# RWKV chunk inverse as two compact 64 x 64 blocks on TensorE tiles of 64 rows and 64 columns

### What is the reference?

```python
RW_HD, RW_HEADS, SEQ, DEPTH, CHUNK = 64, 8, 256, 2, 128

def _rwkv7_scan(r, lw, k, v, kk, a, s0):
    def step(s, inp):
        r_t, lw_t, k_t, v_t, kk_t, a_t = inp
        sa = jnp.einsum('bhk,bhkv->bhv', kk_t, s)
        s = (jnp.exp(lw_t)[..., None] * s
             - (kk_t * a_t)[..., None] * sa[..., None, :]
             + k_t[..., None] * v_t[..., None, :])
        return s, jnp.einsum('bhk,bhkv->bhv', r_t, s)
    ...
```

### What does the change do?

The levels of the inverse up to blocks of 64 touch only the two diagonal 64 x 64 blocks of a head's matrix. `ym`, `lm`, `lmk` (the masked part), `tm` and the masks now hold those two blocks one above the other, as 128 partitions x 64 columns per head. Levels 0 to 4 run each product and each transpose as two tiles, upper rows into upper PSUM partitions and lower rows into lower ones, issued in turn; `xm` is 32 columns wide per head where it was 64. The transposes become fp32 matmuls with an identity of 64. Level 5, which joins the two blocks, works on the block below the diagonal, kept in a tile of its own (`lmx`), and on upper partitions of PSUM alone; VectorE spreads the lower block to its place in the full matrix and clears what it leaves. `lm` is taken from PSUM in three copies of 64 partitions instead of one of 128.

```diff
--- before.py
+++ after.py
@@ -77,8 +77,9 @@
     strict, incl = (p < q), (p <= q)
     neg = np.where(incl, 0.0, -1e30)
     first = ((p // 2 == q // 2) & (p < q))
-    levels = [((p // (2 * n) == q // (2 * n)) & (p % (2 * n) >= n) & (q % (2 * n) < n)) for n in (1, 2, 4, 8, 16, 32, 64)]
-    masks = np.concatenate([strict, incl, first, incl, neg] + levels, 1).astype(f)
+    levels = [((p // (2 * n) == q // (2 * n)) & (p % (2 * n) >= n) & (q % (2 * n) < n)) for n in (1, 2, 4, 8, 16, 32)]
+    diagonal = lambda m: np.concatenate([m[0:64, 0:64], m[64:128, 64:128]], 0)
+    masks = np.concatenate([strict, incl, neg] + [diagonal(m) for m in [first] + levels], 1).astype(f)
 
     inv = (f(10000.0) ** (-np.arange(32, dtype=f) / f(32))).astype(f)
     pos = np.concatenate([np.arange(SEQ), np.full(NS, PAST)]).astype(f)
@@ -139,7 +140,10 @@
     prm0 = put("params_ln0", [128, 32])
     base = put("base_tables", [128, 4, 128])
     ident2 = put("ident2", [128, 64])
-    masks = put("masks", [128, 12, 128])
+    masks = put("masks", [128, 3 * 128 + 7 * 64])
+    strict_incl, incl, neg = masks[:, 0:256], masks[:, 128:256], masks[:, 256:384]
+    dmask = lambda i: masks[:, 384 + 64 * i:448 + 64 * i]
+    upper, lower = slice(0, 64), slice(64, 128)
     gam = put("gammas", [128, 2 * AP_])
     sel = put("selectors", [RW_HEADS, AH + 4, 128])
     sums = put("sum_selectors", [128, AH * AH + AP_ * AH + 4 * RW_HEADS + NS])
@@ -220,12 +224,13 @@
     mq = at("rw_mq", Z, [128, RW_HEADS, 2, CH])
     tok = at("rw_tok", Z + 8192, [128, 3, RW_W])
     zst = at("rw_state", Z + 8192 + 6144, [128, 4, 64])
-    tm = at("rw_t", P_I, [128, RW_HEADS, CH])
+    tm = at("rw_t", P_I, [128, RW_HEADS, CH // 2])
     ym = at("rw_tT", P_I + 4096, [128, RW_HEADS, CH])
     xm = at("rw_x", P_I + 8192, [128, RW_HEADS, CH // 2])
-    lm = at("rw_l", P_I + 12288, [128, RW_HEADS, CH])
+    lm = at("rw_l", P_I + 12288, [128, RW_HEADS, CH // 2])
+    lmx = at("rw_l_below", P_I + 14336, [128, RW_HEADS, CH // 2])
     qb = at("rw_qb", O_H, [128, RW_HEADS, CH])
-    lmk = at("rw_lmask", O_H + 10 * BLK, [128, RW_HEADS, CH])
+    lmk = at("rw_lmask", O_H + 10 * BLK, [128, RW_HEADS, CH // 2])
     wsb = at("rw_w", O_H + 10 * BLK + 4096, [128, RW_W])
     usb = at("rw_u", P_RET + KB * BLK, [128, RW_W])
     yt = at("rw_y", O_L, [128, 4, T])
@@ -998,17 +1003,20 @@
                                   mx[r, 4 + h // 2, cs], start=True, stop=True)
                     last.then_inc(S.rw_l, 1)
 
-                    for lev in range(6):
+                    pe.wait_ge(S.rw_l_kept, 2 * n + 2)
+                    for lev in range(5):
                         bg.to(f'x{c}.{lev}')
                         for q in range(2):
                             m = 12 * n + 2 * lev + q
                             pe.wait_ge(S.rw_masked, m + 1)
                             for e in range(4):
-                                h = 4 * q + e
-                                last = mm(ps[:, 4 + q, 64 * e:64 * e + 64].rearrange("p (b i) -> p b i", i=2 << lev), lmk[:, h, :],
-                                          later(ym[:, h, :], lev), start=True, stop=True)
+                                for r in (upper, lower):
+                                    h = 4 * q + e
+                                    last = mm(ps[r, 4 + q, 32 * e:32 * e + 32].rearrange("p (b i) -> p b i", i=2 << lev), lmk[r, h, :],
+                                              later(ym[r, h, 0:64], lev), start=True, stop=True)
                             for e in range(4 if lev else 0):
-                                last = tr(ps[:, 6 + q, 128 * e:128 * e + 128], ym[:, 4 * q + e, :], ident)
+                                for r in (upper, lower):
+                                    last = mm(ps[r, 6 + q, 64 * e:64 * e + 64], ym[r, 4 * q + e, 0:64], ident2[r, :], start=True, stop=True)
                             last.then_inc(S.rw_x, 1)
                         bg.to(f'y{c}.{lev}')
                         for q in range(2):
@@ -1017,10 +1025,26 @@
                             if not lev and not q:
                                 pe.wait_ge(S.rw_t_first, n + 1)
                             for e in range(4):
-                                h = 4 * q + e
-                                last = mm(ps[:, 6 + q, 64 * e:64 * e + 64], tm[:, h, :], xm[:, h, :],
-                                          start=True, stop=True)
+                                for r in (upper, lower):
+                                    h = 4 * q + e
+                                    last = mm(ps[r, 6 + q, 32 * e:32 * e + 32], tm[r, h, :], xm[r, h, 0:32], start=True, stop=True)
                             last.then_inc(S.rw_tx, 1)
+
+                    bg.to(f'x{c}.5')
+                    for q in range(2):
+                        pe.wait_ge(S.rw_masked, 12 * n + 10 + q + 1)
+                        for e in range(4):
+                            h, ec = 4 * q + e, slice(64 * e, 64 * e + 64)
+                            mm(ps[upper, 4 + q, ec], lmx[lower, h, :], ym[lower, h, 0:64], start=True, stop=True)
+                            last = mm(ps[upper, 6 + q, ec], ym[upper, h, 0:64], ident2[upper, :], start=True, stop=True)
+                        last.then_inc(S.rw_x, 1)
+                    bg.to(f'y{c}.5')
+                    for q in range(2):
+                        pe.wait_ge(S.rw_x_kept, 12 * n + 10 + q + 1)
+                        for e in range(4):
+                            h, ec = 4 * q + e, slice(64 * e, 64 * e + 64)
+                            last = mm(ps[upper, 6 + q, ec], tm[upper, h, :], xm[upper, h, :], start=True, stop=True)
+                        last.then_inc(S.rw_tx, 1)
 
                     bg.to(f'w{c}')
                     pe.wait_ge(S.rw_inverted, 2 * n + 2)
@@ -1215,7 +1239,7 @@
             act.dma_start(prm0_tok[0:16, :], a['ln0_g'].rearrange("(b c) -> b c", c=128)).then_inc(S.start_loaded, 16)
             act.dma_start(prm0_tok[16:32, :], a['ln0_b'].rearrange("(b c) -> b c", c=128)).then_inc(S.start_loaded, 16)
             act.dma_start(ident2[:, :], a['c_ident2']).then_inc(S.tables_loaded, 16)
-            act.dma_start(masks[:, :, :].rearrange("p a b -> p (a b)"), a['c_masks']).then_inc(S.tables_loaded, 16)
+            act.dma_start(masks[:, :], a['c_masks']).then_inc(S.tables_loaded, 16)
             act.dma_start(gam[:, :], a['c_gam']).then_inc(S.tables_loaded, 16)
             act.dma_start(sel[:, :, :].rearrange("p a b -> p (a b)"), a['c_sel']).then_inc(S.tables_loaded, 16)
             act.dma_start(sums[:, :], a['c_sums']).then_inc(S.tables_loaded, 16)
@@ -1423,16 +1447,20 @@
                         act.wait_ge(S.rw_v_mixed, 1)
                         A(vfirst[:, :, :], px[:, 8:12, 0:T], ACT.Copy).then_inc(S.rw_v_first, 1)
                     act.wait_ge(S.rw_l, n + 1)
-                    A(pairs(lm[:, :, :]), halves_of(4, CH, RW_HEADS), ACT.Copy).then_inc(S.rw_l_kept, 1)
+                    for g, r in enumerate((upper, lower)):
+                        last = A(pairs(lm[r, :, :]), halves_of(4, CH, RW_HEADS)[r, :, :, 64 * g:64 * g + 64], ACT.Copy)
+                    last.then_inc(S.rw_l_kept, 1)
+                    A(pairs(lmx[lower, :, :]), halves_of(4, CH, RW_HEADS)[lower, :, :, 0:64], ACT.Copy).then_inc(S.rw_l_kept, 1)
                     for lev in range(6):
                         bg.to(f'x{c}.{lev}')
                         for q in range(2):
                             m = 12 * n + 2 * lev + q
                             hs = slice(4 * q, 4 * q + 4)
                             act.wait_ge(S.rw_x, m + 1)
-                            last = A(xm[:, hs, :], ps[:, 4 + q, 0:2 * CH].rearrange("p (h i) -> p h i", i=CH // 2), ACT.Copy)
+                            r, w = (upper, 64) if lev == 5 else (slice(0, 128), 32)
+                            last = A(xm[r, hs, 0:w], ps[r, 4 + q, 0:4 * w].rearrange("p (h i) -> p h i", i=w), ACT.Copy)
                             if lev:
-                                last = A(tm[:, hs, :], ps[:, 6 + q, :].rearrange("p (h i) -> p h i", i=CH), ACT.Copy)
+                                last = A(tm[r, hs, :], ps[r, 6 + q, 0:256].rearrange("p (h i) -> p h i", i=64), ACT.Copy)
                             last.then_inc(S.rw_x_kept, 1)
                         bg.to(f'y{c}.{lev}')
                     bg.to(f'w{c}')
@@ -1997,35 +2025,47 @@
 
                         dve.wait_ge(S.rw_pairs, 4 * n + 2 * q + 1)
                         pv_ = halves_of(4, 2 * CH, 4)
-                        then(TT(pairs(ym[:, hs, :]), pv_[:, :, :, 0:CH], each2(masks[:, 2, :], 2), ALU.mult))
-                        TT(pairs(qb[:, hs, :]), pv_[:, :, :, CH:2 * CH], each2(masks[:, 3, :], 2), ALU.mult).then_inc(S.rw_pairs_taken, 1)
-                        then(STT(ym[:, hs, :], ym[:, hs, :], -1.0, each(ident, 4), ALU.mult, ALU.add))
+                        for g, r in enumerate((upper, lower)):
```

(38 more changed lines are left out.)

### What does the profiler show before the change?

One profiled execution on the slowest core, in us unless ns is written; L12 is line 12 of the kernel. 1 busy time (PEld: TensorE's weight loads), 2 busy tenths in 40 slices (PEclk: granted clock), 3 DMA queues, 4 the chain that ended last, 5 costly groups with the idle time before them and its releaser, 6 DMA issues.

```text
span 3002.9 us, 54068 instructions
## 1 busy us (share of the span) xinstructions
PE 2877.0 (96%) x22627; PEld 2768.4 (92%) x22627; DVE 1643.3 (55%) x1680; ACT 1181.7 (39%) x1406; POOL 0.2 (0%) x4
## 2 busy tenths in 40 slices
PE   6999999989999999999999999998899999999995
PEld 5988998978999999999998989987899999999995
DVE  5546645548755454544485575465685454554444
ACT  4335332425533333333354453242463333333333
POOL 0000000000000000000000000000000000000000
PEclk9989998889999999999999999998899999999997
DMA  5624222615555555555564532252455555555551
GB/s 171 186 80 141 85 75 84 175 50 163 186 176 178 177 179 177 176 179 171 179 204 123 169 111 71 78 161 67 130 176 175 181 175 178 178 176 182 167 178 64
DMA packets 278656, 445.25 MB, mean 148 GB/s; under 512 B 45124, under 2 KB 75646, under 8 KB 278182
## 3 DMA queue, kind: packets, MB, share of 16 engines
q1 hardware_dynamic: 276888, 439.29, 47.3%
q10 hardware_dynamic: 1600, 3.48, 0.4%
HBM read 430.94 MB, written 11.78 MB: 147 GB/s over the span
## 4 chain that ended last, share of the span: by engine, by line
PE 88%; DVE 7%; ACT 2%; issue 1%; DMA 1%; SPq 0%; ACTq 0%; DVEq 0%
PE psum L635 18%; PE psum L636 18%; PE psum L634 18%; PE psum L667 6%; PE psum L668 5%; PE psum L669 5%; PE psum L1021 1%; PE psum L1008 1%; DVE w_lo L1531 1%; PE psum L864 1%; ACT w_hi L1178 1%; PE psum L657 1%; PE psum L658 1%; PE psum L659 1%; PE psum L854 1%
## 5 line engine op out<-in xcount | busy, mean ns | idle before, releaser
L1527 DVE TENSOR_TENSOR w_lo<-w_raw,w_hi 128x1024 fp32r<-128x1024 f32 x496 | 605.8, 1225 | 708.2 <-ACT w_hi L1165 706.5
L1165 ACT ACTIVATE w_hi<-w_raw 128x1024 fp32r<-128x1024 f32 x508 | 538.4, 1060 | 932.5 <-PE psum L636 923.2
L634 PE MATMUL psum<-x_hi,w_lo 128*128 128x264 f32 (+3 forms) x3072 | 879.2, 286 | 6.6 <-DVE x_lo L1736 6.6
L636 PE MATMUL psum<-x_hi,w_hi 128*128 128x264 f32 (+3 forms) x3072 | 880.0, 286 | 0.0
L635 PE MATMUL psum<-x_lo,w_hi 128*128 128x264 f32 (+3 forms) x3072 | 879.2, 286 | 0.0
L634 PEld LDWEIGHTS psum<-x_hi,w_lo 128*128 128x128 f32 x3072 | 582.4, 190 | 8.0 <-issue 7.3
L635 PEld LDWEIGHTS psum<-x_lo,w_hi 128*128 128x128 f32 x3072 | 581.8, 189 | 0.2
L636 PEld LDWEIGHTS psum<-x_hi,w_hi 128*128 128x128 f32 x3072 | 580.8, 189 | 0.0
L1531 DVE TENSOR_TENSOR w_lo<-w_raw,w_hi 128x1024 fp32r<-128x1024 f32 x304 | 368.1, 1221 | 264.3 <-ACT w_hi L1178 244.4
L1178 ACT ACTIVATE w_hi<-w_raw 128x1024 fp32r<-128x1024 f32 x292 | 304.1, 1055 | 345.3 <-PE psum L669 265.5
L667 PE MATMUL psum<-x_hi,w_lo 128*128 128x264 f32 (+1 forms) x1376 | 416.8, 303 | 5.2 <-DVE w_lo L1531 2.2
(11 more groups left out here) (423 smaller groups left out, 2779.3 us busy)
## 6 DMA issues: line engine op xcount, KB each, us to landing
w_raw<-in_w_in SPq DMA_DIRECT2D x192, 512.0 KB, 3.7
w_raw<-in_w_gate SPq DMA_DIRECT2D x176, 512.0 KB, 3.5
w_raw<-in_w_up SPq DMA_DIRECT2D x176, 512.0 KB, 3.6
w_raw<-in_w_down SPq DMA_DIRECT2D x176, 512.0 KB, 4.7
w_raw<-in_w_out SPq DMA_DIRECT2D x64, 512.0 KB, 4.6
w_raw<-in_w_in SPq DMA_DIRECT2D x16, 262.0 KB, 2.9
r_sample<-in_state_ret SPq DMA_DIRECT2D x6, 512.0 KB, 6.9
out_s_ret<-r_sample SPq DMA_DIRECT2D x6, 512.0 KB, 5.9
```

Source lines behind the costliest of these rows:

```text
L634: mm(out, w1, bh[:, k, 0:nt], start=(k == 0), stop=False)
L636: last = mm(out, w0, bh[:, k, 0:nt], start=False, stop=(k == last_k))
L1165: A(wh[:, j, :, :], raw[:, j, :, :], ACT.Copy).then_inc(S.hi_ready, 1)
L1527: TT(wl[:, j, :, :], raw[:, j, :, :], wh[:, j, :, :].bitcast(F32), ALU.subtract).then_inc(S.lo_ready, 1)
```

### How long did it take before?

| | before |
|---|---|
| median of 3 runs | 3019.73 us (3012.85 to 3021.28) |
| profiled execution, its own time | 3004.65 us |
| its span | 3002.9 us |
| mean granted TensorE clock | 0.966 |
| TensorE matmul busy (PE) | 2877.0 us, 96% |
| TensorE weight load busy (PEld) | 2768.4 us, 92% |
| VectorE busy (DVE) | 1643.3 us, 55% |
| ScalarE busy (ACT) | 1181.7 us, 39% |
| chain that ended last | PE 88%, DVE 7%, ACT 2%, issue 1%, DMA 1% |

### What happened to the run time?

Run time stayed within half a per cent, down by 0.41%.

The changed kernel took 3002.33 us (median of 20 runs, 2991.63 to 3013.30) and the kernel before, over as many runs, 3015.43 us (3004.08 to 3022.71). The ratio is 0.9959 with a 95% interval of 0.9947 to 0.9972: 12 us faster, clear of noise, and about a third of the 34 us that were forecast.

What follows compares the result with a forecast made beforehand. The prediction took TensorE to bound the kernel where the change acts: 102 us of inverse instructions become 63, saving 39 us, less 5 us of new waits, about 34 us. It forecast 2986 us, range 2968 to 3012 us.

Steps and rivals of the forecast that it cites:

- bound by TensorE there: In layer 0's inverses: PE busy 118.15 of 120 us, so TensorE's savings bring the end forward nearly in full.
- Pace of the tiles: In the inverses' products and transposes: alternating 64 x 64 tiles start 0.029 us apart, against 0.11 us per instruction before.
- the forecast's strongest way to a slower kernel: Inverse tiles streaming 32 or 64 columns don't overlap: TensorE work stays near 102 us, total 3038 us; slower overall 0.07.
- The sum of 39 us saved: Four inverses: 928 instructions, 102 us, become 1,792 at 0.029 (52 us) plus level 5's 192 (11 us), saving 39 us.
- New waits of 5 us: In 24 inverse levels: less TensorE work covers other engines' copies and subtractions, costing 0.2 us a level, 5 us.
- The clock: Behind the inverses: thinner work lets granted clock fall; two more 14 us stretches at half clock cost some 13 us.

### Why was the prediction right in direction and wrong in size?

The change kept the inverse's work as 64 x 64 tiles that alternate between upper and lower rows. The forecast was 2986 us, 34 us less, and the kernel took 3002.33 us against 3015.43 before, 12 us less by the ratio of 0.9959. The main cause of the gain is that the 1,984 small loads start 0.029 us apart (those of level 5's last product 0.058) where 928 weight loads of 128 x 128 took 0.11 each; the main cause of its small size is that TensorE pays some 0.36 us to go from the projections' 128-row weights to the small tiles and back, 48 times in the launch, 17 us, and waits 7 us for a copy that the change added. A kernel with the same work and twice as many of these turns took 14.4 us longer than the changed one, at 1.0022 (0.9994 to 1.0049) of the kernel before.

**The kernel is bound by TensorE there, and what TensorE saves comes forward.** Right. The four inverses took 165.1 us before at full clock, and after 150.0 us, or 145.1 at full clock. Over the whole launch the mean of span times granted clock was 2896.7 us in 20 runs of the kernel before and 2876.3 us in nine of the changed kernel beside them (2876.7 us in 20 earlier ones), 20.4 us less.

**Pace of the tiles: 0.029 us instead of 0.11.** Right, also with 32 or 64 columns streamed: 16 loads take 0.46 us. So the forecast's strongest way to a slower kernel, tiles that no longer overlap when they stream that many columns, did not come. The page "TensorEngine Tiling (Array Packing)" of the Trainium skill says under Tiling Modes, Key Properties, that different tiles can run loads and matmuls in parallel. The runs agree, since in the last product of level 5 (which joins the two blocks and works on upper rows alone) they start 0.058 us apart, and with all upper rows issued ahead of all lower rows 32 of them took 1.36 us and not 1.05.

**The sum of 39 us saved (928 loads at 0.11 us against 1,792 at 0.029 and 192 at twice that).** This is the step that failed. It took the pace from the inside of a run of tiles and put its ends, the way in and the way out, at nothing. A seam from a projection load to a small tile is 0.33 us where it was 0.12, and back 0.18 to 0.20 where the pace alone would give 0.03: 0.21 and 0.16, about 0.36 us a round trip, 17 us for 48. Under the same heading the skill's page says that "Changing tiling mode (not just tile) drains the TensorE"; the trace agrees in that the way into the small tiles takes 0.33 us against 0.12. The price stood in the trace of the kernel before as well, where it goes to weights on half the rows, and even at the 128 sampled tiles of 64 x 64 from which the forecast took its pace:

```profile
331.58 0.19 PEld L668 LDWEIGHTS psum<-x_lo,w_hi 128*128 128x128 f32 x1
331.70 0.19 PEld L669 LDWEIGHTS psum<-x_hi,w_hi 128*128 128x128 f32 x1
332.04 0.97 PEld L997 LDWEIGHTS psum<-rw_kk_a 64*128 64x128 f32 x16
333.13 0.19 PEld L667 LDWEIGHTS psum<-x_hi,w_lo 128*128 128x128 f32 x1
...
493.33 0.19 PEld L669 LDWEIGHTS psum<-x_hi,w_hi 128*128 128x128 f32 x1
493.67 3.81 PEld L1075 LDWEIGHTS psum<-p_rw,rw_sample 64*64 64x64 f32 x128
```

It is 0.34 us from 331.70 to 332.04, just ahead of the first inverse, and 0.34 us from 493.33 to 493.67. That could have been read before the change was made.

**New waits of 5 us, 0.2 for each level.** The size was near by luck, the place was wrong. The levels got no new waits: in a typical one nothing stands between the groups but the seams, and the longest wait in one, for another copy of ScalarE in the first inverse, was 1.3 us before and is 1.0 us after. What TensorE newly waits for is the third copy of the matrix, 1.8 us ahead of each of four inverses, 7.1 us, because the new wait stands ahead of the projection tiles that could cover it. That is plain in the diff, and the forecast did not name it. With the wait put behind those tiles, the time at full clock fell by 6.6 us and the kernel took 2987.20 us against 3003.64.

**Together**, at full clock: the forecast's 39 us less 17 and 7 leave 15, and 20 were measured. Added up from the starts in the two traces, the 928 loads of before took 101.8 us, as forecast, and the 1,984 small ones 58.4 us where 63 were put down. Most of that is level 5 (3 us): its first product and transposes also alternate between the row halves, so that 128 of its 192 instructions run at 0.029 and not at 0.055 us. So 43.4 us were saved, less 17.8 for the seams and 7.4 around the new wait. Of the 2 us that are still missing, about one is that the ordinary waits within the levels are a little shorter than before; the other is within the rounding of windows and clock.

**The clock.** The forecast named it as the way to a slower kernel. It did fall a little: span times the missing share of the clock is 118.7 us in the mean of 20 runs of the kernel before and 125.4 us in nine of the changed kernel beside them (124.2 us in 20 earlier ones), so some 7 of the 20 us were lost again, which leaves 13 to 14. In four profiles of kernels with the new wait, half clock stood in three, two, two and two of the four inverses, twice for 40 us and more; in the two profiles without that wait, of the kernel before and of the one with the wait moved, it stood in none of them. In the first inverse of the changed kernel the wait ends at 335.51 us, and from 335.62 us on each load takes 0.32 us in place of 0.19. This points to the idle 1.8 us as a cause, and the mean clock (0.9582 with the wait, 0.9612 in four runs with it moved) goes the same way, but so few runs don't settle it. Where in the launch the rest of the clock goes was not tried.

### What carries over to other kernels?

When small tiles are put between large ones, count the changes of tile shape as well as the instructions: here one round trip cost as much as twelve of the small tiles, so a given number of small tiles gains more in few long runs than in many short ones. The runs show this from one side: twice as many turns cost 14.4 us; fewer were not tried. Read the seam's price in the trace of the kernel before, at any place where it already changes the shape. And place a new wait behind the filler work that can cover it: here moving that one line took 16 us off the changed kernel (four runs), about 7 of them the wait itself.

### What did the runs show of the hardware?

- The 0.33 us are paid for weights of 64 rows or of 64 columns. In the trace of before, the seam from a projection load is in most places 0.33 to 0.34 us into loads of 64 rows x 128 columns, of 128 rows x 64 columns and of 64 x 64, and 0.12 us into 128 x 128. It is not paid for every smaller shape: into a load of 128 rows x 48 columns it is 0.13 us, all four times. Behind other loads of 128 x 128 it can be shorter, 0.26 us (ahead of the product with rw_state) or 0.31 us (ahead of the one with a_state).
- Overlap reaches across groups, and tiles can start out of the order of the program: with the upper rows of each group issued ahead of its lower rows, the first load of the next group's upper rows started ahead of the last three of this one's lower rows, in each of the 20 pairs of groups of the levels' second product. The order cost 15.5 us at full clock (one run) instead of some 45 without overlap, an estimate from 0.055 us for each of 1,792 instructions.
- Two row halves could write the same PSUM bank, in different partitions, without losing the pace: their loads start 0.029 us apart, as do those of the sampled rows' tiles in the kernel before, whose halves write different banks.
